# Gates of a hybrid attention layer: seven block products in place of eight, with the sums on GpSimd

## The chip, the cores and the metric

One Trainium2 chip, and of it one core. The metric is the device time of one launch in microseconds. Three runs of the kernel before took 1584.26, 1586.64 and 1588.12 us, median 1586.64.

## What is computed

One inference step of a decoder layer, for a prompt of 528 tokens (16 meta tokens and 512 others) and 8 sample sequences of 8 new tokens with 4096 past tokens each. All is float32. The 528 + 64 = 592 tokens are normed to `h` and projected; two attention branches follow, a latent one and a sparse one whose keys an indexer picks; each branch is gated:

```python
h = rms_norm(x, lw['norm1_g'])
gate_a, gate_b = h @ w_in[:, 3176:4200], h @ w_in[:, 4200:5224]     # 1024 columns each
o = (jax.nn.sigmoid(gate_a) * jnp.einsum('blv,vd->bld', mla_o, lw['w_br_a'])
     + jax.nn.sigmoid(gate_b) * jnp.einsum('blv,vd->bld', dsa_o, lw['w_br_b']))
x = x + jnp.einsum('bld,de->ble', o, lw['w_o'])
```

(The second line puts the slices of the combined input projection in short form.) A gated MLP with a short convolution and a last norm follow.

## The kernel before

The program is written engine by engine: each engine has its own list of instructions in order, and semaphores tie them (`tick` counts an event up, `upto` gives the count to wait for). Nothing is planned at run time, so an engine that waits holds back everything behind it in its list.

**Stages.** Input projections in units of one token tile (128 tokens, the last 80): index queries, latents, queries, `qb`, `kb`, `vb` (keys and values of the sparse branch). Then the gates. Then the *latent stage* for the 8 sample sequences (`pe_latent`, `act_latent`, `dve_latent`), the prompt's attention, the branch outputs and the MLP. Tokens lie in columns, 592 of them: `hT` holds `h` turned, 8 blocks of 128 features.

**The gates.** There are 16 tiles of 128 gate columns (`gate_tiles`). For each one `pe_unit` (L735) makes 16 matmuls: 8 feature blocks for columns 0 to 375 into one PSUM bank, 8 for columns 376 to 591 into the next. ScalarE applies the sigmoid out of PSUM, one activation for the first bank (L529) and three for the second (L531), and SP stores the tile to a scratch tensor in DRAM (L1009); the gates come back later. Four banks go round. The weights are four chunks of 2 MB (`g0` to `g3`, 512 columns each) in a ring of two, loaded by SP (L472): `g2` and `g3` go out when the chunk in their place has been used. Every float32 matmul and weight load appears as two records in the trace.

**What runs beside the gates.** *VectorE* is one chain. It picks the best 256 past keys of each sample query with rounds of MAX8, FIND_INDEX8 and MATCH_REPLACE8 over 2056 scores (L1291 to L1295). Then `find_rows` (L1300 to L1348) turns picked positions into row numbers of the paged caches: for each of 31 pages, a TENSOR_SCALAR (L1324) and a TENSOR_TENSOR (L1325) on 64 x 256 numbers, and similar steps. Then `dve_own_masks` (L1425 to L1462) makes the masks of two prompt tiles by rounds of MAX8 and MATCH_REPLACE8 (L1429, L1430) and counts `own_masks` up. `act_latent`, ScalarE's list for the latent stage, begins with waits for the end of the gates (`phase_a_done`) and for `own_masks`; TensorE's transposes of the latent stage go through ScalarE's copies (L813). *TensorE* and *ScalarE* do a few products and ReLUs for the prompt's index scores between the gate tiles (`pe_own_index`, `act_own_index`, tiles 2, 3, 4 and 8). *GpSimd* issues the first indirect load of `kpe` and waits for the end of the gates; then it issues the loads of latents (L987) and of key rows (L1985), which VectorE multiplies with the queries (L1957). *SP* stores the tiles, and after the second one waits for the end of the picks to move half of them between partitions.

**The MLP's up-projection** already has the form that the change gives the gates: seven products of 296 columns (L2283), sums of weight blocks by GpSimd (`sum_weights`, L2582 to L2588), and beside them VectorE's joins of products (L2669, one input in PSUM) and its convolution (L2707 to L2712, inputs in SBUF).

The lines that the steps below touch:

```python
def act_latent(act):
    phase_a_done(act)
    act.wait_ge(sem("own_masks"), upto("own_masks"))
...
elif i <= NPG:
    p = i - 1
    link(dve.tensor_scalar(hit[q], page_f[q], float(p), pages_f[q, p:p + 1], ALU.is_equal, ALU.mult))
    link(dve.tensor_tensor(phys[q], phys[q], hit[q], ALU.add))
```

Of the kernel before, what the change touches and what calls it, by code (L numbers as in the profile page):

```python
# [22 lines left out]
KD = D // 128  # L23
# [36 lines left out]
    "product": "keysT_used ffn_product late_product piece_used index_dots index_new_dots wcol_dots weighed index_new_weighed latent_dots scored_p branch_dots out_dots up_done new_dots",  # L60
    "turn_out": "turned_act sturn_out pturn_out sel_out state_out conv_turned_out conv_w_out "
                "o_s_out v_sums_out ffn_copied y_copied",
    "squared": "x_squared c_squared x2_squared y_squared",
    "root": "x_root c_root x2_root y_root",
    "exped": "exped_p sel_exped",
# [73 lines left out]
def trunk(nc, I, O, scratch, events):  # L139
    ctx = ExitStack()  # L140
    with ctx:
# [42 lines left out]
        A = Region(mem, K.at, 53200)  # L184
        hT = A.take(KD, NCOL)
        ckvT = A.take(2, NCOL)
        w_ring = A.take(2, 4608)
# [5 lines left out]
        ta, tb = A.take(512), A.take(512)  # L193
        gkv = A.take(KVL)
        wuk = A.take(2, 512)

# [44 lines left out]


        TAIL, SAMP = slice(512, 528), slice(528, NCOL)
        SECOND = [(slice(UP_A, 512), slice(0, 512 - UP_A)), (SAMP, slice(512 - UP_A, 576 - UP_A)),
                  (TAIL, slice(576 - UP_A, UP_B))]
        s_sel, head_max, head_sum = S2.take(H, 128 + NS), S2.take(8), S2.take(8)


# [32 lines left out]
        G = Region(mem, heads_at, 53200)  # L281
        G.at = A.at - 1024 - KVL - 1024 - 3 * 512 - 5 * 128 - 5 * 288 - 2 * QL
        relu_4 = G.take(2, NP)
        G.take(2 * QL + 5 * 288 - 2 * NP)
        fold4, own_16 = G.take(128), G.take(16)
        G.take(5 * 128 - 144)
        relu_1 = G.take(H, 256)
        G.take(512 + KVL)
# [89 lines left out]
        units += [("gt", i) for i in range(len(gate_tiles))]  # L378
        gate_out = ckvT
        banks, before = {}, {}  # L380
        user, n = [None] * 4, 0
        for u in units:
            banks[u], before[u] = [], []
            for _ in range({"cq": 2, "uq": 2, "wt": 0, "gt": 2}.get(u[0], 1)):
# [68 lines left out]
        def load_w(sp, name):  # L453
# [15 lines left out]
            else:  # L469
                at = {"c0": 0, "c1": 512, "g0": C_GA, "g1": C_GB, "g2": C_GA + 512, "g3": C_GB + 512}.get(name)  # L470
                at = chunk_at[name][0] if at is None else at
                sp.dma_start(dst, w[:, :, at:at + 512]).then_inc(sem(f"w_{name}_in"), tick(f"w_{name}_in", name, by=16))  # L472

        def store_rows(gp, src, to_p, to_s, m, name):
            tp = rows2(to_p[0, 0])
            if m < 4:
                gp.dma_start(tp[128 * m:128 * m + 128, :], src).then_inc(
                    sem(f"stored_{name}_p" + (str(m) if name == "kb" else "")),
                    tick(f"stored_{name}_p" + (str(m) if name == "kb" else ""), m, by=16))
            else:  # L480
                gp.dma_start(tp[512:528, :], src[NS:NS + 16]).then_inc(
                    sem(f"stored_{name}_p" + (str(m) if name == "kb" else "")),
                    tick(f"stored_{name}_p" + (str(m) if name == "kb" else ""), m, by=16))
                gp.dma_start(rows3(to_s[0]), src[0:NS]).then_inc(sem(f"stored_{name}_s"), tick(f"stored_{name}_s", m, by=16))

        def act_unit(act, u):
            kind, m = u
            if kind in ("qi", "uq", "qb", "kb", "wt"):
                return
            b = banks[u]  # L490

            act.wait_ge(sem("product"), upto("product", *u))
            if kind == "sm":
# [13 lines left out]
            elif kind == "kn":  # L507
                act.copy(kT[0:64, 2 * m, 0:512], PS[0:64, b[0], :])
                act.copy(kT[0:64, 2 * m + 1, 0:512], PS[64:128, b[0], :]).then_inc(
                    sem("unit_act"), tick("unit_act", *u))  # L510
            elif kind == "kl":
                for par in range(2):
                    ins = act.copy(kT[0:64, par:H:2, 512:528],
                                   PS[64 * par:64 * par + 64, b[0], 0:64].rearrange("p (h n) -> p h n", h=4))
                ins.then_inc(sem("unit_act"), tick("unit_act", *u))
            elif kind == "ql":
                act.copy(ql_s[:, m, :].rearrange("p (b h t) -> p h b t", b=NB, h=H),
                                PS[:, b[0], :].rearrange("p (h b t) -> p h b t", h=H, b=NB)).then_inc(
                    sem("unit_act"), tick("unit_act", *u))
            elif kind == "vm":  # L520
                r = slice(0, 128 if m < 4 else 16)
                act.copy(vm[r, m, :], PS[r, b[0], :]).then_inc(sem("unit_act"), tick("unit_act", *u))
            elif kind == "vb":
                r = slice(0, TW[m])
                act.copy(vb[r, m, :], PS[r, b[0], :]).then_inc(sem("unit_act"), tick("unit_act", *u))
            elif kind == "gt":
                if m >= 2:
                    act.wait_ge(sem(f"gates_stored{m % 2}"), upto(f"gates_stored{m % 2}", m - 2))
                act.activation(gate_out[:, m % 2, 0:UP_A], PS[:, b[0], 0:UP_A], ACT.Sigmoid)  # L529
                for to, at in SECOND:  # L530
                    ins = act.activation(gate_out[:, m % 2, to], PS[:, b[1], at], ACT.Sigmoid)  # L531
                ins.then_inc(sem("unit_act"), tick("unit_act", *u))

        def act_turn(act, key):
            kind, m, j = key
# [119 lines left out]
        def wait_unit_read(pe, u):  # L655
# [10 lines left out]
            else:  # L666
                pe.wait_ge(sem("unit_act"), upto("unit_act", *u))

        def pe_unit(pe, u):
            kind, m = u  # L670
            for v in before[u]:
                if v:
                    wait_unit_read(pe, v)
# [50 lines left out]
            elif kind == "vm":  # L724
                pe.wait_ge(sem("wuv_in"), upto("wuv_in", 0))
                cols = token_cols(m) if m < 4 else slice(LAST, LAST + 16)
                n = 128 if m < 4 else 16
                ins = groups(0, wuv, 2, ckvT, 512)
            elif kind == "gt":
                name = f"g{m // 4}"  # L730
                pe.wait_ge(sem(f"w_{name}_in"), upto(f"w_{name}_in", name))
                at = 128 * (m % 4)
# [47 lines left out]
        def gates_done(eng):  # L780

            for i in range(2):
                eng.wait_ge(sem(f"gates_stored{i}"), upto(f"gates_stored{i}", len(gate_tiles) - 2 + i))

        def phase_a_done(eng):

            eng.wait_ge(sem("product"), upto("product", "gt", len(gate_tiles) - 1))
            eng.wait_ge(sem("unit_act"), upto("unit_act", "gt", len(gate_tiles) - 1))
# [214 lines left out]
        def sp_gates(sp):  # L1003
            for b in range(NB):
                sp.dma_start(pages_q[8 * b:8 * b + 8, :], I["page_table"][b].partition_broadcast(8)).then_inc(
                    sem("tables_in"), tick("tables_in", by=16))
            for i, (j, ft) in enumerate(gate_tiles):
                sp.wait_ge(sem("unit_act"), upto("unit_act", "gt", i))
                sp.dma_start(scratch["gates"][:, j, ft, :], gate_out[:, i % 2, :]).then_inc(  # L1009
                    sem(f"gates_stored{i % 2}"), tick(f"gates_stored{i % 2}", i, by=16))  # L1010
                if i in (3, 7):
                    load_w(sp, f"g{i // 4 + 2}")
                if i == 1:
# [38 lines left out]
        def pe_latent(pe):  # L1052
# [12 lines left out]
            def dots(b):  # L1065
# [6 lines left out]
                for k in range(4):  # L1072
# [3 lines left out]
                        close(b - 2)  # L1076

                    if b == 0 and k == 0:
                        wait_unit_read(pe, ("gt", len(gate_tiles) - 1))
# [1805 lines left out]
        def _(gp):  # L2885
# [17 lines left out]
            for kind in ("kb", "vb"):  # L2903
                if kind == "vb":
                    gp.wait_ge(sem("heads_stored"), upto("heads_stored"))
                    for n in range(2):
                        gp_latent_load(gp, n)
                for m in range(NTILE):
                    if kind == "kb":
                        gp.wait_ge(sem("b_roped"), upto("b_roped", kind, m))  # L2910
                        src, names = tok[:, units_tok[(kind, m)]], ("new_k_p", "new_k_s")
                    else:
                        gp.wait_ge(sem("unit_act"), upto("unit_act", kind, m))
# [21 lines left out]
        def _(act):  # L2935
# [8 lines left out]
            for i, u in enumerate(units + [None]):  # L2944
# [1 line left out]
                    act_turn(act, ("sm", 4, 0))  # L2946
                    act_index(act)
                if u and u[0] == "gt":
                    act_own_index(act, u[1])
                if u:  # L2950
                    act_unit(act, u)
                if i and u != ("cq", 0):
# [58 lines left out]
        def _(pe):  # L3011
# [41 lines left out]
            for i, u in enumerate(units + [None]):  # L3053
# [2 lines left out]
                    unit_turns(("sm", 4))  # L3056
                    pe_index(pe)
                if u and u[0] == "gt":
                    pe_own_index(pe, u[1])
                if u:  # L3060
                    pe_unit(pe, u)
                if i == 1:
# [98 lines left out]
```

## Time and profile before

| | |
|---|---|
| median of three runs | 1586.64 us |
| the profiled execution | 1590.6 us, of it the span 1588.8 us |
| TensorE busy | 1512.6 us, 95% |
| VectorE busy | 978.7 us, 62% |
| ScalarE, GpSimd busy | 433.1 us, 430.4 us, 27% each |
| granted TensorE clock, mean | 0.978 of full speed |
| gates on TensorE (L735) | 129.0 us in 512 records |

Times in the profile are microseconds from the start of the span. Busy times of engines overlap, so they don't add to the span. "Idle before" names the time that an engine stood still ahead of an instruction, and what ended it.

### The profile page before, as it was taken

Reading aid. Unit: us, or ns where it says so; the run is one execution under the profiler, and the core shown is the slowest. Engines: PE = TensorE matmul, PEld = TensorE weight load, DVE = VectorE, ACT = ScalarE, POOL = GpSimd, SP = SyncE. Lnnn points to the kernel's source line nnn. Section 1 sums busy time; section 2 is a strip of 40 time slices with the busy share of each in tenths; the row PEclk is TensorE's granted clock in tenths of the full one; section 3 lists DMA queues with packets and bytes.
Section 4 is the critical chain, followed back from the end, with each engine's and each line's share of the span. In section 5 each row is a group of like instructions: output and inputs, shape, how many; then the busy total and the mean of one; then the engine's idle time right before and its main releaser. Section 6 shows DMA issues by size and latency. Waiting matters only on the chain.

```text
span 1588.8 us, 22098 instructions
## 1 busy us (share of the span) xinstructions
PE 1512.6 (95%) x8569; PEld 979.2 (62%) x8569; DVE 978.7 (62%) x1744; ACT 433.1 (27%) x1151; POOL 430.4 (27%) x420
## 2 busy tenths in 40 slices
PE   5999999999999979999988999999999999999996
PEld 3554455344677746666564666745777777777774
DVE  3436799999999297887747745313545445484223
ACT  2131323001111345545457645011111212110002
POOL 1100000001000477667457761020333333300000
PEclk9989998999999999999999999999999999999998
DMA  6531033024330578878877872530212222142201
GB/s 172 200 120 64 12 108 126 28 81 192 121 136 39 210 227 316 282 277 329 249 235 206 306 223 75 203 110 0 78 58 77 80 80 80 50 136 73 78 0 60
DMA packets 93509, 218.40 MB, mean 137 GB/s; under 512 B 13274, under 2 KB 48878, under 8 KB 89422
## 3 DMA queue, kind: packets, MB, share of 16 engines
q0 software_dynamic: 26864, 116.66, 21.3%
q1 hardware_dynamic: 66542, 100.33, 19.3%
q8 instruction: 69, 1.13, 0.3%
q14 instruction: 34, 0.28, 0.1%
HBM read 199.99 MB, written 16.84 MB: 136 GB/s over the span
## 4 chain that ended last, share of the span: by engine, by line
PE 79%; issue 8%; DVE 6%; DMA 3%; ACT 2%; POOL 1%; SPq 0%; DVEq 0%; POOLq 0%; ACTq 0%
PE PS L2283 19%; PE PS L684 13%; PE PS L2364 10%; PE PS L2215 4%; PE PS L803 4%; PE PS L1153 4%; PE PS L1087 3%; PE PS L705 2%; PE PS L1747 2%; PE PS L735 2%; PE PS L2190 2%; PE PS L1629 2%; PE PS L1729 1%; PE PS L3021 1%; PE PS L837 1%
## 5 line engine op out<-in xcount | busy, mean ns | idle before, releaser
L2283 PE MATMUL PS<-mem 128*128 128x296 f32 x1232 | 309.5, 412 | 0.6 <-DVE mem L2669 0.6
L2283 PEld LDWEIGHTS PS<-mem 128*128 128x128 f32 x1232 | 231.7, 189 | 75.9 <-issue 1.2
L684 PE MATMUL PS<-mem 128*128 128x512 f32 (+3 forms) x580 | 235.7, 562 | 0.0
L1985 POOL DMA_INDIRECT mem<-in_cache_dsa_k,mem x128 | 138.5, 1082 | 146.0 <-issue 135.0
L684 PEld LDWEIGHTS PS<-mem 128*128 128x128 f32 (+1 forms) x580 | 101.0, 187 | 121.1 <-issue 120.9
L2364 PE MATMUL PS<-mem 128*128 128x296 f32 x616 | 155.9, 412 | 0.7 <-issue 0.7
L1985 POOL DMA_INDIRECT mem<-in_cache_dsa_v,mem x128 | 124.3, 971 | 74.2 <-PE PS L1729 36.7
L2364 PEld LDWEIGHTS PS<-mem 128*128 128x128 f32 x616 | 115.6, 189 | 38.0 <-issue 1.1
L735 PE MATMUL PS<-mem 128*128 128x216 f32 (+1 forms) x512 | 129.0, 412 | 0.0
L2669 DVE TENSOR_TENSOR mem<-mem,PS 128x296 f32<-128x296 f32 x88 | 40.6, 462 | 138.3 <-PE PS L2283 137.1
L735 PEld LDWEIGHTS PS<-mem 128*128 128x128 f32 x512 | 94.9, 189 | 33.8 <-ACT mem L531 0.7
L2582 POOL TENSOR_TENSOR mem<-mem 128x512 f32<-128x512 f32 x22 | 28.4, 1290 | 312.5 <-PE PS L2283 235.1
L803 PE MATMUL PS<-mem 128*128 128x128 f32 (+1 forms) x714 | 96.1, 291 | 13.2 <-ACT mem L813 7.0
L813 ACT COPY mem<-PS 128x512 f32<-128x512 f32 (+1 forms) x192 | 93.7, 600 | 50.0 <-PE PS L803 48.9
L1957 DVE TENSOR_TENSOR mem<-mem 128x1024 f32<-128x1024 f32 x64 | 78.5, 1226 | 44.3 <-DMA mem<-in_cache_dsa_k,mem 27.7
L803 PEld LDWEIGHTS PS<-mem 128*128 128x128 f32 (+1 forms) x714 | 83.4, 149 | 29.1 <-issue 9.9
L1960 DVE TENSOR_REDUCE mem<-mem 128x16 f32<-128x1024 f32 x64 | 78.2, 1222 | 2.2
L1291 DVE MAX8 mem<-mem 128x8 f32<-128x2056 f32 x32 | 73.7, 2304 | 0.9
L1293 DVE FIND_INDEX8 mem<-mem 128x8 uint32<-128x2056 f32 x32 | 73.4, 2294 | 0.0
L1295 DVE MATCH_REPLACE8 mem<-mem 128x2056 f32<-128x2056 f32 x32 | 73.1, 2284 | 0.0
L2215 PE MATMUL PS<-mem 128*128 128x512 f32 (+1 forms) x160 | 69.5, 592 | 0.0
L1087 PE MATMUL PS<-mem 128*64 128x512 f32 x256 | 64.0, 610 | 0.0
(357 smaller groups left out, 2041.2 us busy)
## 6 DMA issues: line engine op xcount, KB each, us to landing
mem<-in_w_in SPq DMA_DIRECT2D x10, 2048.0 KB, 8.2
mem<-in_w_ffn_g SPq DMA_DIRECT2D x11, 1024.0 KB, 5.4
mem<-in_w_ffn_u SPq DMA_DIRECT2D x11, 1024.0 KB, 5.4
mem<-in_w_ffn_d SPq DMA_DIRECT2D x8, 1408.0 KB, 9.1
tmp_gates<-mem SPq DMA_DIRECT2D x16, 296.0 KB, 2.1
mem<-tmp_gates SPq DMA_DIRECT2D x16, 296.0 KB, 4.3
mem<-in_w_o SPq DMA_DIRECT2D x2, 2048.0 KB, 10.5
mem<-in_x_prompt SPq DMA_DIRECT2D x6, 512.0 KB, 12.3
```

Of the source, the lines that this page charges most:

```text
L684: ins = pe.matmul(PS[0:n, b[bank], out_at:out_at + width], left[:, k, cols], w[:, k, at:at + width], start=k == 0, stop=k == k_range - 1)
L735: ins = pe.matmul(PS[:, bank, 0:c.stop - c.start], w_view(name)[:, k, at:at + 128], hT[:, k, c], start=k == 0, stop=k == KD - 1)
L803: ins = pe.transpose(bank[0:w, n, 0:k], src, ident[0:k, 0:k])
L813: act.copy(dst, src).then_inc(sem("sturn_out"), tick("sturn_out", key))
L1087: ins = pe.matmul(PS[64 * u:64 * u + 64, k % 2, :], q2[f], latT(("c", b, k, u, f)), start=f == 0, stop=False, skip_group_check=True)
L1291: link(dve.max(top, pick_scores))
L1957: dve.tensor_tensor(k, k, q_tok2.unsqueeze(1).to_broadcast([128, 2, 512]), ALU.mult).then_inc(sem("k_used"), tick("k_used", q))
L1960: dve.tensor_reduce(dots_k[:, :, 2 * q:2 * q + 2].rearrange("p h t -> p t h"), rows[:, q % 5, :].rearrange("p (t h d) -> p t h d", t=2, h= ...
L1985: gp.indirect_dma_start(rows[:, q % 5, 512 * f:512 * f + 512], None, pool_rows, bass.IndirectOffsetOnAxis(ap=kq_no[:, 2 * q + f:2 * q + f ...
L2215: ins = pe.matmul(PS[0:TW[m], 4 + 2 * (m % 2) + n, :], o_mixT[:, k, token_cols(m)], w_out[:, n, k, :], start=k == 0, stop=k == KD - 1)
L2283: ins = pe.matmul(PS[:, ffn_bank(mat, i), 0:HT], left[:, k, :], right[:, k, :], start=i in (1, 5, 6) and k == 0, stop=i in (2, 3, 4) and k ...
L2364: ins = pe.matmul(PS[:, late_bank(q, i), 0:HT], left[:, p, :], right[:, p, :], start=i in (1, 3, 6) and p == 0, stop=i in (2, 4, 5) and p ...
```

## The change

The 16 gate tiles become 8 pairs. For a pair, the 8 feature blocks are split into two halves of four, the two tiles are the two column blocks of a 2 x 2 block matrix of weights, and the 592 tokens are two halves of 296. A 2 x 2 block product by seven products in place of eight is made of sums of weight blocks, sums of token blocks, and sums of products. GpSimd makes the token sums once (four of 128x1184, three of them ahead of the value projections' stores, the fourth behind them), four weight sums of 128x512 for each pair, one pair ahead, and five sums of products ("joins") of 128x296 for each pair. Since GpSimd doesn't read PSUM here, ScalarE first copies products to SBUF; products 2, 4 and 3 accumulate in the banks of 1, 7 and 5 after those were copied. A pair takes three banks of the four. Two weight blocks and one token block are overwritten by their sums. The own-index pieces 2g and 2g+1 go ahead of pair g and behind its second product. GpSimd's first `kpe` load goes behind the third pair. Cut to its core:

```diff
+        def gp_token_sum(gp, i):
+            h11, h12, h21, h22 = h_blocks
...
+            out, one, other = {1: (g_t1, h12, h11), 2: (g_t2, h22, g_t1), 3: (g_t3, h22, h12), 4: (h12, h21, g_t2)}[i]
+            gp.tensor_tensor(out, one, other, ALU.subtract).then_inc(sem("t_summed"), tick("t_summed", i))
+
+        def gp_gate_sum(gp, g, i):
+            w, at = w_view(f"g{g // 2}"), 256 * (g % 2)
+            w11, w12 = w[:, 0:4, at:at + 128], w[:, 4:8, at:at + 128]
+            w21, w22 = w[:, 0:4, at + 128:at + 256], w[:, 4:8, at + 128:at + 256]
...
+            out, one, other, op = {3: (s3, w11, w21, ALU.subtract), 1: (w21, w21, w22, ALU.add),
+                                   2: (s2, w21, w11, ALU.subtract), 4: (s4, w12, s2, ALU.subtract)}[i]
+            gp.tensor_tensor(out, one, other, op).then_inc(sem("g_summed"), tick("g_summed", g, i))
+
+        def gp_gate_join(gp, g, key, kept_no, out, one, other):
+            gp.wait_ge(sem("gate_kept"), upto("gate_kept", g, kept_no))
+            gp.tensor_tensor(out, one, other, ALU.add).then_inc(sem("gate_joined"), tick("gate_joined", g, key))
+
+        def gp_gates(gp, g):
+            gp_gate_join(gp, g, 6, 6, g_six, g_six, g_one)
+            if g + 1 < NG:
+                gp_gate_sum(gp, g + 1, 3)
+                gp_gate_sum(gp, g + 1, 1)
+            gp_gate_join(gp, g, 7, 7, g_seven, g_seven, g_one)
+            gp.wait_ge(sem("gate_joined"), upto("gate_joined", g, 7))
+            gp_gate_join(gp, g, 22, 5, g_seven, g_seven, g_five)
+            if g + 1 < NG:
+                gp_gate_sum(gp, g + 1, 2)
+                gp_gate_sum(gp, g + 1, 4)
+            gp_gate_join(gp, g, 21, 4, g_four, g_four, g_one)
+            gp_gate_join(gp, g, 12, 3, g_three, g_three, g_six)
...
-                act.activation(gate_out[:, m % 2, 0:UP_A], PS[:, b[0], 0:UP_A], ACT.Sigmoid)
...
+        def act_gates(act, g):
+            def keep(i, dst):
+                act.wait_ge(sem("product"), upto("product", "gt", g, i))
+                act.copy(dst, gate_bank(g, i)).then_inc(sem("gate_kept"), tick("gate_kept", g, i))
...
+        def pe_gates(pe, g):
...
+            for i, left, right in ((1, w11, h11), (6, s2, g_t2), (5, w21, g_t1), (7, s3, g_t3), (2, w12, h21),
+                                   (4, w22, h12), (3, s4, h22)):
...
+                else:
+                    pe.wait_ge(sem("gate_kept"), upto("gate_kept", g, {7: 6, 2: 1, 4: 7, 3: 5}[i]))
+                if i in (6, 5, 7, 3):
+                    pe.wait_ge(sem("g_summed"), upto("g_summed", g, {6: 2, 5: 1, 7: 3, 3: 4}[i]))
...
+                for k in range(4):
+                    ins = pe.matmul(gate_bank(g, i), left[:, k, :], right[:, k, :], start=i in (1, 6, 5) and k == 0,
+                                    stop=i in (2, 4, 3) and k == 3, skip_group_check=True)
...
-                for bank, c in ((b[0], slice(0, UP_A)), (b[1], slice(UP_A, NCOL))):
-                    for k in range(KD):
-                        ins = pe.matmul(PS[:, bank, 0:c.stop - c.start], w_view(name)[:, k, at:at + 128], hT[:, k, c],
-                                        start=k == 0, stop=k == KD - 1)
...
+            for g in range(NG):
+                for slot in (1, 0):
...
+                    sp.dma_start(scratch["gates"][:, j, ft, :], gate_out[:, slot, :]).then_inc(
+                        sem(f"gates_stored{slot}"), tick(f"gates_stored{slot}", g, by=16))
+                if g in (1, 3):
+                    load_w(sp, f"g{g // 2 + 2}")
...
+                    for i in (1, 2, 3):
+                        gp_token_sum(gp, i)
...
-            gp_kpe_load(gp, 0)
+            gp_token_sum(gp, 4)
+            for g in range(NG):
+                gp_gates(gp, g)
+                if g == 2:
+                    gp_kpe_load(gp, 0)
```

## Rows read from the trace of the kernel before

**Rows 1.** The page, part 1: busy time, share of the span, instructions.

```profile
PE 1512.6 (95%) x8569; PEld 979.2 (62%) x8569; DVE 978.7 (62%) x1744; ACT 433.1 (27%) x1151; POOL 430.4 (27%) x420
```

**Rows 2.** Busy time by stretches of the gate stage; last PEclk, DMA share, GB/s.

```profile
396.00:426.00 30.00, 30.00 (x145) 20.62 (x144) 29.66 (x22) 6.75 (x20) 1.07 (x2) 1.00 0.27 97
426.00:469.00 43.00, 43.00 (x176) 31.42 (x175) 37.87 (x108) 5.37 (x24) 0.99 (x1) 1.00 0.37 127
469.00:520.00 51.00, 51.00 (x207) 38.14 (x206) 47.98 (x124) 5.11 (x24) 0.00 (x0) 1.00 0.17 67
520.00:530.00 10.00, 10.00 (x48) 7.92 (x47) 0.00 (x0) 1.35 (x6) 0.00 (x0) 1.00 0.08 30
```

**Rows 3.** Waits, 395 to 531 us: total us, times, longest.

```profile
DVE mem L1468 <- ACT mem L531: 10.8, 1, 10.8
```

**Rows 4.** Timeline of the gate stage: start, duration, engine, line, operation.

```profile
428.63 0.28 DVE L1309 CAST mem<-mem 64x256 f32<-64x256 uint32 x1 [1.56 <-DMA mem<-mem]
...
468.92 0.22 DVE L1348 COPY mem<-mem 64x128 f32<-64x128 f32 x1
...
519.60 0.29 DVE L1460 TENSOR_TENSOR mem<-mem 128x128 f32<-128x128 f32 x1
...
529.89 0.47 ACT L531 ACTIVATE mem<-PS 128x136 f32<-128x136 f32 x3
530.43 4.99 ACT L813 COPY mem<-PS 128x512 f32<-128x512 f32 x10
```

**Rows 5.** The page, part 5: products of the up-projections and of the gates.

```profile
L2283 PE MATMUL PS<-mem 128*128 128x296 f32 x1232 | 309.5, 412 | 0.6 <-DVE mem L2669 0.6
...
L735 PE MATMUL PS<-mem 128*128 128x216 f32 (+1 forms) x512 | 129.0, 412 | 0.0
```

**Rows 6.** Single lines of the up-projections: durations in ns, min/median/max.

```profile
L2582 POOL TENSOR_TENSOR mem<-mem x22: 1265/1274/1656, 1038.2 to 1386.3; 128x512 f32<-128x512 f32 x22
...
L2712 DVE SCALAR_TENSOR_TENSOR mem<-mem x44: 277/279/1295, 1133.1 to 1411.8; 128x64 f32<-128x64 f32 x44
...
L2708 DVE TENSOR_SCALAR mem<-mem x22: 300/303/1266, 1132.1 to 1409.7; 128x64 f32<-128x64 f32 x22
...
L2707 DVE TENSOR_SCALAR mem<-mem x22: 549/1179/1584, 1131.6 to 1409.3; 128x528 f32<-128x528 f32 x22
...
L2669 DVE TENSOR_TENSOR mem<-mem,PS x88: 453/462/466, 1116.8 to 1415.7; 128x296 f32<-128x296 f32 x88
```

**Rows 7.** The page, part 6: KB each, us from issue to landing.

```profile
mem<-in_w_in SPq DMA_DIRECT2D x10, 2048.0 KB, 8.2
```

**Rows 8.** VectorE's costliest lines, 428 to 470 us: busy us, mean ns.

```profile
L1325 DVE TENSOR_TENSOR mem<-mem 64x256 f32<-64x256 f32 x31 | 13.0, 419 | 1.1
L1324 DVE TENSOR_SCALAR mem<-mem 64x256 f32<-64x256 f32 x31 | 10.7, 346 | 1.1
```

**Rows 9.** Timelines of VectorE and GpSimd in the up-projections, 1133 to 1140 us.

```profile
1133.42 0.77 DVE L2710 SCALAR_TENSOR_TENSOR mem<-mem 128x528 f32<-128x528 f32 x1
1134.11 1.29 DVE L2712 SCALAR_TENSOR_TENSOR mem<-mem 128x64 f32<-128x64 f32 x1
...
1138.46 1.27 DVE L2708 TENSOR_SCALAR mem<-mem 128x64 f32<-128x64 f32 x1
...
1133.66 1.66 POOL L2582 TENSOR_TENSOR mem<-mem 128x512 f32<-128x512 f32 x1 [3.49 <-PE PS L2283]
...
1138.10 1.57 POOL L2588 TENSOR_TENSOR mem<-mem 128x512 f32<-128x512 f32 x1
```

**Rows 10.** Timelines and one stretch of the latent stage's start.

```profile
556.25 1.23 DVE L1957 TENSOR_TENSOR mem<-mem 128x1024 f32<-128x1024 f32 x1 [3.81 <-DMA mem<-in_cache_dsa_k,mem]
...
582.15 1.97 PE L803 MATMUL PS<-mem 128*128 128x128 f32 x16
...
584.27 1.84 POOL L987 DMA_INDIRECT mem<-in_cache_mla_ckv,mem  x1 [0.30 <-issue]
...
596.32 6.52 PE L803 MATMUL PS<-mem 128*128 128x128 f32 x32 [6.24 <-DMA mem<-in_cache_mla_ckv,mem]
...
597.00:603.00 6.00, 6.00 (x35) 6.00 (x33) 4.84 (x4) 4.07 (x8) 4.78 (x5) 0.57 0.97 398
```

More of the change, by code:

```diff
@@ L192, in trunk @@
         tok = A.take(3, 512)
-        ta, tb = A.take(512), A.take(512)
+        ta = A.take(512)
+        tb_at = A.at
+        tb = A.take(512)
         gkv = A.take(KVL)
@@ L383, in trunk @@
             banks[u], before[u] = [], []
-            for _ in range({"cq": 2, "uq": 2, "wt": 0, "gt": 2}.get(u[0], 1)):
+            for _ in range({"cq": 2, "uq": 2, "wt": 0, "gt": 3}.get(u[0], 1)):
                 banks[u].append(n % 4)
@@ L490, in act_unit @@
             b = banks[u]
+            if kind == "gt":
+                act_gates(act, m)
+                return
             act.wait_ge(sem("product"), upto("product", *u))
@@ new lines, in act_gates, with second @@
+        def act_gates(act, g):
+            def keep(i, dst):
+                act.wait_ge(sem("product"), upto("product", "gt", g, i))
+                act.copy(dst, gate_bank(g, i)).then_inc(sem("gate_kept"), tick("gate_kept", g, i))
+            def second(slot, src, last_of_pair=False):
+                for to, at in SECOND:
+                    ins = act.activation(gate_out[:, slot, to], src[:, at], ACT.Sigmoid)
+                if last_of_pair:
+                    ins.then_inc(sem("unit_act"), tick("unit_act", "gt", g))
+            if g == 0:
+                act.wait_ge(sem("heads_stored"), upto("heads_stored"))
+            else:
+                act.wait_ge(sem("gate_joined"), upto("gate_joined", g - 1, 21))
+            keep(1, g_one)
+            if g:
+                act.wait_ge(sem("gate_joined"), upto("gate_joined", g - 1, 12))
+            keep(6, g_six)
+            act_own_index(act, 2 * g + 1)
+            if g:
+                act.wait_ge(sem("gate_joined"), upto("gate_joined", g - 1, 22))
+            keep(5, g_five)
+            if g == 0:
+                wait_stored(act, "vb")
+                act.wait_ge(sem("stored_vb_s"), upto("stored_vb_s", 4))
+            keep(7, g_seven)
+            act.wait_ge(sem("product"), upto("product", "gt", g, 2))
+            if g:
+                act.wait_ge(sem("gates_stored0"), upto("gates_stored0", g - 1))
+            act.activation(gate_out[:, 0, 0:HT], gate_bank(g, 2), ACT.Sigmoid).then_inc(
+                sem("gate_kept"), tick("gate_kept", g, 2))
+            act.wait_ge(sem("gate_joined"), upto("gate_joined", g, 22))
+            if g:
+                act.wait_ge(sem("gates_stored1"), upto("gates_stored1", g - 1))
+            second(1, g_seven)
+            keep(4, g_four)
+            act.wait_ge(sem("gate_joined"), upto("gate_joined", g, 21))
+            act.activation(gate_out[:, 1, 0:HT], g_four, ACT.Sigmoid).then_inc(
+                sem("gate_kept"), tick("gate_kept", g, 21))
+            keep(3, g_three)
+            act.wait_ge(sem("gate_joined"), upto("gate_joined", g, 12))
+            second(0, g_three, True)
@@ L1006, in sp_gates @@
                     sem("tables_in"), tick("tables_in", by=16))
[L1007 to L1013, printed above, removed]
+            for g in range(NG):
+                for slot in (1, 0):
+                    j, ft = gate_tiles[2 * g + slot]
+                    if slot:
+                        sp.wait_ge(sem("gate_kept"), upto("gate_kept", g, 21))
+                    else:
+                        sp.wait_ge(sem("unit_act"), upto("unit_act", "gt", g))
+                    sp.dma_start(scratch["gates"][:, j, ft, :], gate_out[:, slot, :]).then_inc(
+                        sem(f"gates_stored{slot}"), tick(f"gates_stored{slot}", g, by=16))
+                if g in (1, 3):
+                    load_w(sp, f"g{g // 2 + 2}")
+                if g == 0:
                     sp.wait_ge(sem("picks_done"), upto("picks_done"))
@@ L2912, in _ @@
                     else:
+                        if m == 2:
+                            for i in (3, 1, 2, 4):
+                                gp_gate_sum(gp, 0, i)
                         gp.wait_ge(sem("unit_act"), upto("unit_act", kind, m))
```

89 lines of the change are left out of this document (71 added, 18 removed).

## The prediction

> **What bounds the kernel now.** The page's first part shows TensorE busy for 95% of the span [rows 1], so seven products for eight look like a sure gain. An average over stages hides what matters, so I read next the table by stretches of the gate stage. There TensorE has no idle time, but VectorE runs beside it almost without a pause too, up to 520, and only from 520 to 530 does it do nothing [rows 2]. The chain of waits says the same: VectorE's first instruction of the latent stage waits 10.8 us for the last sigmoid [rows 3]. The timeline of the stage gives the marks that I need [rows 4]. After a 1.56 us wait for a transfer, the work on found rows begins at 428.63 and ends with the copy of 468.92. The masks of the own tokens end at 519.60 + 0.29 = 519.9. The last sigmoid starts at 529.89, and ScalarE's first copy of the latent stage comes at 530.43. That copy needs two things, the end of the gates and `own_masks` from VectorE. Today the gates come last, and VectorE's slack is 530.4 - 519.9 = 10.5 us. **So at most 10.5 us of any gain in the gates can be had at that point**, and less if VectorE becomes slower.
>
> **What the change takes from TensorE.** Before: 16 tiles of 16 matmuls, 512 records at 129.0 us. The up-projections already use products of 296 columns, at 309.5 / 1232 = 0.251 us a record [rows 5]. After: 8 pairs x 7 products x 4 matmuls x 2 records = 448 records, 112.5 us. The saving is 16.5 us; the products would end at about 529.5 - 16.5 = 513. A product is 8 records, 2.01 us, and a pair 14.07 us. The own-index matmuls stay, in the same order.
>
> **What it adds.** Per pair, GpSimd does four sums of 128x512 (1.27 us each in the up-projections, [rows 6]) and five joins of 128x296. No join of this size is in the trace: by proportion one is 296/512 x 1.27 = 0.73 us, and it can't exceed 1.27. I take 0.75, as most of the time goes with the elements. That is 4 x 1.27 + 5 x 0.75 = 8.8 us of 14.07, so GpSimd keeps up by itself, and so do ScalarE's copies, which it has time for (5 us of work in 43, [rows 2]). Each join stands two or more products ahead of the product that needs its bank. The three first token sums lie in the value projections, where GpSimd only issues stores; the fourth is needed five products (10 us) into the first pair. I cost all this at nothing on TensorE; without that cover a product would wait a join, under 1 us each.
>
> **What moves in the queues.** SP issues the same stores and loads. Its load of the third weight chunk goes behind the stores of the second pair, at about 428, and lands in 8.2 us [rows 7]; GpSimd first needs it in the fourth pair, at about 446. GpSimd's first `kpe` load now stands behind three pairs, still 70 us ahead of its use. The gathers of key rows stay behind the end of the gates and come 15 us earlier. All of these I cost at nothing.
>
> **What GpSimd's sums do to VectorE.** This decides. The work on found rows is 31 scalar steps of 0.346 us and 31 two-input steps of 0.419 us, 62 of the 108 instructions of that stretch [rows 2, 8], and most of the others are of the same kinds, all SBUF to SBUF. The up-projections show such instructions beside GpSimd's sums, and there the engines do not run together [rows 9]. A GpSimd sum began at 1133.66 while VectorE was busy and took 1.66 us for 1.27. The two-input instruction of 64 columns behind it took 1.29 us for 0.28, ending when the sum ended. At 1138.46 a scalar step took 1.27 us for 0.30. The shapes over the whole run agree: 279 median and 1295 longest, 303 and 1266, and for 528 columns 549 shortest and 1179 median [rows 6]. An instruction with one input in SBUF and one in PSUM stayed at 453 to 466 ns, though many fell on sums [rows 6]. So VectorE loses 1.295 - 0.279 = 1.02 or 1.266 - 0.303 = 0.96, say 1.0 us per sum, and 1.0 - (1.27 - 0.75) = 0.5 us per join. That is 4 x 1.0 + 5 x 0.5 = 6.5 us a pair.
>
> Counted back from 513, six pairs of 14.07 us reach to about 428: the work on found rows falls on the third to the seventh pair. Five pairs cost 32.5 us; by the first join of the eighth pair, at about 503.5, 75 us have passed, 42.5 of them VectorE's, and it needs 40.5. So this work ends at about 502 and not 469. The masks behind it are almost all single-input searches, and only the eighth pair's joins lie beside them: I take no loss. **`own_masks` comes at 519.9 + 32.5 = 552.4**, and ScalarE starts the latent stage there and not at 530.4: +22.0 us, whatever TensorE saved.
>
> The bounds of this price: below, the 528-column step at its median, 1.179 - 0.549 = 0.63 per sum and 0.11 per join, 3.1 us a pair, 15.4 in all, `own_masks` at 535.3 and +4.9. Above, the whole length of each GpSimd instruction, which is a rival below.
>
> **What comes back.** While VectorE is late, GpSimd and the DMA queues are not: the key rows and latents of the first batches lie ready. Before, VectorE waited 3.81 us for a key row at 556.25: that goes. TensorE waited 6.24 us for latents at 596.32 [rows 10], whose load was issued at 584.27 behind gathers that GpSimd had got behind with; between 0 and 6.24 I take 3, since the load still needs a slot that TensorE frees. Against it, TensorE stands idle for some 35 us: after that wait of 6.24 us its granted clock was 0.57 in the next stretch, between its two levels of 1.2 and 2.4 GHz, and 32 transposes took 6.52 us where 16 had taken 1.97. That is 2.6 us more. Sum: -3.8 - 3 + 2.6 = -4.2.
>
> **The forecast:** +22.0 - 4.2 = +17.8 us. The profiled execution took 1590.6 us (span 1588.8), 4 us over the median of the three runs shown, 1586.64; I set the difference on the median: 1586.6 + 17.8 = 1604.4 us.
>
> **The rivals.**
> - *The hold lasts for the whole GpSimd instruction.* Then a pair costs 4 x 1.27 + 5 x 0.75 = 8.8 us, five pairs 44, and as the work on found rows is then not over at the eighth pair, its joins (3.0) add to it: `own_masks` at about 567, +36.6 - 4.2, **1619 us**. Against it, VectorE's blocked rows show 0.96 to 1.02 lost of 1.27, with the start of the instruction already behind it when the sum ends [rows 6, 9]. The Trainium skill states this rule (SBUF — State Buffer, Who interferes with whom): the pair of ports shared by VectorE and GpSimd is held for a full instruction, by two-input and 2-port operations, while other one-input operations do not contend. It speaks against this change, and the row of one SBUF input that stayed at 453 to 466 ns agrees with its second half. Chance 0.12.
> - *VectorE does not lose, GpSimd does.* The sum of 1133.66 gave way as well, 1.66 for 1.27. If in a dense row of short VectorE steps it is always GpSimd that waits, some 0.3 us for each of 9 instructions, a pair needs 8.8 + 2.7 = 11.5 us of 14.07: it still fits. Then `own_masks` stays at 519.9, behind the products at 513, and the stage ends 10.5 us earlier, with the 3.8 us of the key row on top: **1572 us**, faster. It decides if the work on found rows ends before some 479 (469 plus the slack). Against it: all three blocked shapes [rows 6] waited until the sum ended. Chance 0.12.
> - *The loss is at its lower bound*, 15.4 us, and the early transfers give back 4: +4.9 - 4.2, **1587 us**, no change. It needs that most VectorE steps arrive late in a sum, which steps that follow one another without a pause don't. Chance 0.06.
> - That the change does not do what it says (joins that are late, so that TensorE waits and the products end at 530 again) would not alter the forecast: VectorE is later still.
>
> **How the numbers follow.** The forecast has the rest, 0.70. A measurement of this kernel tells about 0.3%, 5 us, from no change. Faster by more: the second rival, 0.12. Within: the third, 0.06. Slower: 0.70 + 0.12 = 0.82. The range runs from the lower bound, 1588, over the whole-length rival with some spread in what comes back, 1622; it leaves out the fast rival and little else.
>
> **What would show it.** In the profile after: products of 128x296 at 0.251 us, some 448 records, ending near 513; GpSimd with 40 joins and 28 sums of weights beside the pairs, several sums over 1.27 us; the scalar and two-input steps on 64x256 with means near twice their 0.346 and 0.419, and longest ones over 1.2; the copy that was at 468.92 near 502; the masks' end near 552; TensorE idle between about 515 and 552 with ScalarE waiting for VectorE; a low granted clock behind it. The forecast is wrong if these steps keep their means, or if ScalarE's first copy comes ahead of 530.

## The result, and the profile after

The changed kernel takes **1606.61 us** (median of four runs, 1605.51 to 1607.16) against 1586.37 us (1584.26 to 1588.12) for the kernel before on the same chip: ratio 1.0116, interval [1.0101, 1.0131]. It is slower. The profiled execution's span went from 1588.8 to 1605.4 us, +16.6.

TensorE does get its work done sooner. The page's part 5 of the changed kernel answers to [rows 5]:

```profile
L810 PE MATMUL PS<-mem 128*128 128x296 f32 x448 | 113.1, 413 | 0.0
```

That is 15.9 us less than the 129.0 of before. But the table by stretches of the changed kernel (columns PE, PEld, DVE, ACT, POOL busy, then granted clock, DMA share, GB/s) shows what stands behind the last product:

```profile
426.00:469.00 43.00, 43.00 (x176) 31.98 (x175) 39.82 (x65) 13.89 (x46) 28.93 (x28) 1.00 0.48 164
469.00:513.80 44.80, 44.80 (x182) 33.83 (x181) 42.58 (x76) 13.66 (x44) 26.00 (x26) 1.00 0.10 41
513.80:550.00 36.20, 1.89 (x17) 1.65 (x15) 34.01 (x91) 1.04 (x4) 13.53 (x14) 0.59 0.63 229
...
552.00:562.00 10.00, 10.00 (x81) 8.34 (x79) 2.27 (x2) 5.03 (x12) 1.89 (x2) 0.84 0.19 54
562.00:572.00 10.00, 10.00 (x83) 6.70 (x82) 2.26 (x7) 5.54 (x11) 0.00 (x0) 0.85 0.01 2
...
614.00:620.00 6.00, 6.00 (x40) 5.11 (x40) 4.90 (x4) 5.05 (x10) 4.78 (x5) 0.82 0.99 411
```

In the stretch from 426 to 469 VectorE is about as busy as in [rows 2], with 65 instructions in place of 108: it does the same kind of work more slowly. From 513.8 to 550 TensorE stands still while VectorE works on. The chain of waits (total, times, longest) names the two links:

```profile
PE PS L946 <- ACT mem L956: 35.9, 1, 35.9
ACT mem L956 <- DVE mem L1608: 35.0, 1, 35.0
```

Before, it was VectorE that waited, 10.8 us, for the last sigmoid [rows 3]. The timeline gives the marks that answer to [rows 4] and [rows 10]:

```profile
428.98 0.29 DVE L1457 CAST mem<-mem 64x256 f32<-64x256 uint32 x1 [1.06 <-DMA mem<-mem]
...
498.96 0.77 DVE L1496 COPY mem<-mem 64x128 f32<-64x128 f32 x1
...
513.78 1.91 PE L946 MATMUL PS<-mem 128*128 128x128 f32 x16
...
550.20 0.29 DVE L1608 TENSOR_TENSOR mem<-mem 128x128 f32<-128x128 f32 x1
...
550.90 3.23 ACT L956 COPY mem<-PS 128x512 f32<-128x512 f32 x6 [34.96 <-DVE mem L1608]
...
574.14 1.23 DVE L2105 TENSOR_TENSOR mem<-mem 128x1024 f32<-128x1024 f32 x1
...
613.26 5.11 PE L946 MATMUL PS<-mem 128*128 128x128 f32 x32 [5.90 <-DMA mem<-in_cache_mla_ckv,mem]
```

The work on found rows runs from 428.98 to 499.73, 70.75 us (before: 428.63 to 469.14, 40.51 us). `own_masks` comes at 550.49 (519.89), and ScalarE starts the latent stage at 550.90 (530.43): +20.5 us. In these two executions the kernel is 3.9 us quicker than before from there to the end (16.6 - 20.5). But the profiled execution of the kernel before lay 4.2 us above the median of its runs (1590.6 against 1586.37), the one after only 0.6 above. By the medians the change costs 20.2 us, about as much as the start moved, so it is not shown that anything comes back behind the start.

The steps of the found rows themselves, VectorE's costliest lines in 428 to 515 us (busy us, mean ns), beside [rows 8]:

```profile
L1473 DVE TENSOR_TENSOR mem<-mem 64x256 f32<-64x256 f32 x31 | 26.5, 853 | 1.1
L1472 DVE TENSOR_SCALAR mem<-mem 64x256 f32<-64x256 f32 x31 | 21.9, 707 | 1.1
...
L1490 DVE TENSOR_REDUCE mem<-mem 64x1 f32<-64x256 f32 x8 | 3.3, 411 | 0.3
```

Both kinds of step doubled; the reduction beside them, one input and one number out per row, stayed at 411 ns (412 before). Put the timelines of VectorE and GpSimd side by side (443 to 451 us; L529 is a join, L525 two sums):

```profile
443.13 0.42 DVE L1473 TENSOR_TENSOR mem<-mem 64x256 f32<-64x256 f32 x1
...
447.94 0.79 DVE L1472 TENSOR_SCALAR mem<-mem 64x256 f32<-64x256 f32 x1
448.76 1.38 DVE L1473 TENSOR_TENSOR mem<-mem 64x256 f32<-64x256 f32 x1
450.17 1.25 DVE L1472 TENSOR_SCALAR mem<-mem 64x256 f32<-64x256 f32 x1
...
447.53 1.04 POOL L529 TENSOR_TENSOR mem<-mem 128x296 f32<-128x296 f32 x1 [1.75 <-ACT mem L608]
448.54 2.73 POOL L525 TENSOR_TENSOR mem<-mem 128x512 f32<-128x512 f32 x2
```

In these rows about one VectorE step gets through per GpSimd instruction. During two sums (2.73 us) two steps take 1.38 + 1.25 us that need 0.42 + 0.35 by themselves: 0.93 lost per sum. The join of 447.53 ends at 448.57, and the step of 447.94 just behind it, at 448.73: 0.44 lost. Between GpSimd's instructions, as at 443.13, a step takes its usual time again.

### The profile page after: what moved, and what is told of

Read it like the earlier page. It is cut to its first block, busy times and chain, and to the rows that moved or that the text cites. A ratio compares the mean times of both kernels' runs of the same rounds, so it can differ in the third digit from the quotient of the medians.

```text
span 1605.4 us, 22161 instructions
## 1 busy us (share of the span) xinstructions
PE 1498.8 (93%) x8505; PEld 970.1 (60%) x8505; DVE 1010.5 (63%) x1744; ACT 453.8 (28%) x1199; POOL 514.9 (32%) x496
## 4 chain that ended last, share of the span: by engine, by line
PE 72%; DVE 19%; DMA 3%; issue 2%; POOL 2%; ACT 1%; SPq 0%; DVEq 0%; ACTq 0%
PE PS L2431 19%; PE PS L835 11%; PE PS L2512 9%; PE PS L2363 4%; PE PS L946 4%; PE PS L1235 3%; PE PS L1301 3%; PE PS L856 2%; DVE mem L1443 2%; DVE mem L1441 2%; PE PS L1895 2%; DVE mem L1439 2%; PE PS L2338 2%; POOL mem L2133 2%; DVE mem L1473 2%
## 5 line engine op out<-in xcount | busy, mean ns | idle before, releaser
L2431 PE MATMUL PS<-mem 128*128 128x296 f32 x1232 | 309.5, 412 | 0.6 <-DVE mem L2817 0.6
L2431 PEld LDWEIGHTS PS<-mem 128*128 128x128 f32 x1232 | 231.8, 189 | 75.8 <-issue 1.1
L2512 PE MATMUL PS<-mem 128*128 128x296 f32 x616 | 155.8, 412 | 0.7 <-issue 0.7
L2512 PEld LDWEIGHTS PS<-mem 128*128 128x128 f32 x616 | 115.6, 189 | 37.9 <-issue 1.1
L810 PE MATMUL PS<-mem 128*128 128x296 f32 x448 | 113.1, 413 | 0.0
L810 PEld LDWEIGHTS PS<-mem 128*128 128x128 f32 x448 | 84.3, 189 | 27.8 <-issue 1.2
```

What stands on the lines that cost most here:

```text
L810: ins = pe.matmul(gate_bank(g, i), left[:, k, :], right[:, k, :], start=i in (1, 6, 5) and k == 0, stop=i in (2, 4, 3) and k == 3, skip_gr ...
L2431: ins = pe.matmul(PS[:, ffn_bank(mat, i), 0:HT], left[:, k, :], right[:, k, :], start=i in (1, 5, 6) and k == 0, stop=i in (2, 3, 4) and k ...
L2512: ins = pe.matmul(PS[:, late_bank(q, i), 0:HT], left[:, p, :], right[:, p, :], start=i in (1, 3, 6) and p == 0, stop=i in (2, 4, 5) and p ...
```

## The experiments

The line numbers shift by a few lines from kernel to kernel; the operations are the same. "Start" is ScalarE's first copy of the latent stage.

**1. Sums and joins of two columns.** From the third pair on, GpSimd's instructions keep their places and their waits, but work on 2 columns.

```diff
         def gp_gate_sum(gp, g, i):
...
+            if g >= 2:
+                out, one, other = (v[:, :, 0:2] for v in (out, one, other))
...
         def gp_gate_join(gp, g, key, kept_no, out, one, other):
...
+            if g >= 2:
+                out, one, other = (v[:, 0:2] for v in (out, one, other))
```

> The changed kernel, but from the third pair on GpSimd's sums of weights and its joins work on 2 columns each in place of 128 and 296 (the rest of those sums is not computed). Products, copies, waits and queues stay. My theory (VectorE's steps on found rows are held by GpSimd's sums): those steps return to means near 0.35 and 0.42 us, the found rows end near 471 in place of 499.7, own_masks near 522 in place of 550.5, ScalarE's first copy of the latent stage comes right behind it, and the time is 1574 to 1580 us. Rival (the loss comes from TensorE's long stop, from what was moved in the queues, or from the form of the products): the time stays within 5 us of 1606.

Measured: 1578.7 us (1573.41 to 1583.91), ratio to the kernel before 0.9946 [0.9927, 0.9964]. VectorE's lines (428 to 515 us), then the marks of the timeline:

```profile
L1477 DVE TENSOR_TENSOR mem<-mem 64x256 f32<-64x256 f32 x31 | 13.2, 424 | 1.1
L1476 DVE TENSOR_SCALAR mem<-mem 64x256 f32<-64x256 f32 x31 | 10.7, 346 | 1.1
```

and

```profile
428.48 0.29 DVE L1461 CAST mem<-mem 64x256 f32<-64x256 uint32 x1 [1.04 <-DMA mem<-mem]
...
469.01 0.22 DVE L1500 COPY mem<-mem 64x128 f32<-64x128 f32 x1
...
520.44 3.23 ACT L960 COPY mem<-PS 128x512 f32<-128x512 f32 x6 [5.62 <-DVE mem L1612]
```

The steps are back, the found rows take 40.75 us (428.48 to 469.23; before 40.51), and the start comes ahead of before. So the loss lies in the amount of GpSimd's work, not in the new order, the waits, the three banks or ScalarE's copies. Even now VectorE comes last at the start: of the 15.9 us that TensorE saves, 10.0 show there (530.43 - 520.44), close to the 10.5 us of slack that VectorE had before.

**2. and 3. Sums alone, joins alone.** In one kernel only the joins work on 2 columns, in the other only the sums (one of the two edits above in each).

> The changed kernel, but from the third pair on GpSimd's joins work on 2 columns (the rest of the joins is not computed); the sums of weights are whole. Prediction's price of 1.0 us a sum: five pairs lose 20 us, the found rows end near 490, own_masks near 541. Rival, held for the whole instruction of 1.27 us: own_masks near 546. Rival, only the step that is under way is held (0.63 us a sum): near 533.

> The changed kernel, but from the third pair on the sums of weights work on 2 columns (the rest of them is not computed); the joins are whole. Price of 0.5 us a join: five pairs lose 12.5 us less what two joins in a row save, own_masks near 532. Held for the whole join of 0.81 us: near 540. At 0.11 us a join: near 523. The losses of this run and of the run with whole sums should add to the 30.6 us of the changed kernel if the price goes by the instruction.

Measured, one run each: 1590.65 us with the sums whole, 1584.99 with the joins whole. The timelines give the first and last step of the found rows and the start of the latent stage, the lines GpSimd's instructions beside the found rows. Sums alone:

```profile
427.19 0.29 DVE L1459 CAST mem<-mem 64x256 f32<-64x256 uint32 x1 [0.88 <-DMA mem<-mem]
...
482.14 0.22 DVE L1498 COPY mem<-mem 64x128 f32<-64x128 f32 x1
...
533.54 3.23 ACT L958 COPY mem<-PS 128x512 f32<-128x512 f32 x6 [20.02 <-DVE mem L1610]
```

and, over the found rows,

```profile
L525 POOL TENSOR_TENSOR mem<-mem 128x512 f32<-128x512 f32 x16 | 20.9, 1304 | 0.6
```

Joins alone:

```profile
427.86 0.29 DVE L1459 CAST mem<-mem 64x256 f32<-64x256 uint32 x1 [1.04 <-DMA mem<-mem]
...
475.61 0.73 DVE L1498 COPY mem<-mem 64x128 f32<-64x128 f32 x1
...
528.40 3.23 ACT L958 COPY mem<-PS 128x512 f32<-128x512 f32 x6 [13.58 <-DVE mem L1610]
```

and

```profile
L531 POOL TENSOR_TENSOR mem<-mem 128x296 f32<-128x296 f32 x16 | 13.7, 857 | 29.4 <-ACT mem L610 29.2
```

The found rows start up to 1.3 us earlier here than in experiment 1, so their lengths are compared and not their ends. With sums alone they take 55.17 us (427.19 to 482.36), with joins alone 48.48 (427.86 to 476.34), against 40.75. So 16 sums cost 14.4 us, 0.90 each, and 16 joins 7.7 us, 0.48 each. Per instruction that is some 0.4 us less than GpSimd's own time (1.30 and 0.86), about the length of one VectorE step. At these prices the 20 sums and 25 joins beside the found rows of the changed kernel come to 20 x 0.90 + 25 x 0.48 = 30 us, and there the rows took 70.75 - 40.75 = 30.0 us more: the price goes by the instruction.

Both expectations put the loss too high (20 us for the sums, `own_masks` near 532 for the joins; ScalarE started at 528.40). They multiplied by the instructions of five pairs, but work that is held less is over sooner and meets fewer of them, 16 of each kind. That the sums alone end near the 533 of the rival with 0.63 us a sum is chance: it counted 20 sums, and at 0.63 the 16 would have cost 10.1 us.

**4. The kernel before, with the sums added.** GpSimd adds numbers in spare memory beside the 16 plain tiles, from the fourth tile on as many and as wide for two tiles as the change makes for a pair; nobody uses the sums. The gates and everything else stay.

```diff
+            for g in range(2, 8):
+                gp.wait_ge(sem("unit_act"), upto("unit_act", "gt", 2 * g - 1))
+                for i, n in enumerate((296, 512, 512, 296, 296, 512, 512, 296, 296)):
...
+                        gp.tensor_tensor(spare[i % 2][:, 0:n], spare[2][:, 0:n], spare[3][:, 0:n], ALU.add).then_inc(
+                            sem("spare_summed"), tick("spare_summed", g, i))
```

> The kernel before, whole, with GpSimd adding numbers in spare memory that nobody reads: behind each second gate tile from the fourth on, four sums of 512 and five of 296 columns as a pair has them (behind the last one the five alone). TensorE keeps its eight products. My theory: VectorE loses some 6 us in each period of 16 us, the found rows end near 494 and own_masks near 545, behind the end of the gates at 530, so ScalarE starts the latent stage near 545 and the time is 1596 to 1603 us, though nothing that TensorE does has changed. Rival (the sums alone do no harm): 1586 us, own_masks near 520.

Measured: 1600.27 us (1599.22 to 1603.0), ratio 1.0088 [1.0071, 1.0105]. VectorE's lines, then the marks of the timeline:

```profile
L1325 DVE TENSOR_TENSOR mem<-mem 64x256 f32<-64x256 f32 x31 | 22.5, 726 | 1.1
L1324 DVE TENSOR_SCALAR mem<-mem 64x256 f32<-64x256 f32 x31 | 21.2, 685 | 1.1
```

and

```profile
428.97 0.29 DVE L1309 CAST mem<-mem 64x256 f32<-64x256 uint32 x1 [1.56 <-DMA mem<-mem]
...
492.72 0.22 DVE L1348 COPY mem<-mem 64x128 f32<-64x128 f32 x1
...
544.11 3.23 ACT L813 COPY mem<-PS 128x512 f32<-128x512 f32 x6 [13.41 <-DVE mem L1460]
```

GpSimd's additions by themselves, without one change to the gates, make the kernel before slower by 13 to 14 us: the found rows take 63.97 us (428.97 to 492.94), 23.5 more than before, and VectorE, not the gates, decides the start. Beside them lie 16 sums and 20 joins, 24 us at the prices of experiments 2 and 3. With experiment 1 this shows the cause from both sides.

**5. Fills in place of sums.** From the third pair on, sums and joins become fills of the same blocks with zeros: GpSimd writes as much as the changed kernel and reads nothing (the gates of those pairs lack their sums). A fill is also shorter: 0.53 us for 128x512 and 0.35 for 128x296, at the median.

```diff
+            if g >= 2:
+                gp.memset(out, 0.0).then_inc(sem("g_summed"), tick("g_summed", g, i))
+                return
```

> From the third pair of feature tiles on, GpSimd's weight sums and joins are replaced by filling the same output block with zeros: as many GpSimd instructions with the same outputs, which write memory and read none of it, so the gate outputs of those pairs lack their sums. My theory (what holds VectorE is the traffic of GpSimd's two operands in the memory both share): the two-input steps of the found rows (64x256, 418 ns by themselves) stay near 418 ns beside a fill, or lengthen much less than the 853 ns mean of the changed kernel; the one-input 2x steps (346 ns) may lengthen. If both stay, the found rows end near 470 us (469.2 with two-column sums and joins) and ScalarE's latent stage starts near 522. Rival (any long GpSimd instruction holds VectorE, whatever it reads): both steps lengthen alike, by the fill's whole time or near it; the found rows then end later than 475 and the latent start lies above 526. Middle: only the one-input steps are held, the two-input ones not; the found rows then end at 472 to 478 and ScalarE starts at 524 to 530.

Measured, one run: 1577.13 us. The two lines alone (ns min/median/max),

```profile
L1479 DVE TENSOR_TENSOR mem<-mem x31: 417/418/420, 431.9 to 459.5; 64x256 f32<-64x256 f32 x31
...
L1478 DVE TENSOR_SCALAR mem<-mem x31: 345/347/1049, 430.8 to 459.2; 64x256 f32<-64x256 f32 x31
```

then the timelines of VectorE and GpSimd, and the start:

```profile
426.41 0.29 DVE L1463 CAST mem<-mem 64x256 f32<-64x256 uint32 x1 [1.04 <-DMA mem<-mem]
...
444.85 0.56 DVE L1478 TENSOR_SCALAR mem<-mem 64x256 f32<-64x256 f32 x1
445.45 0.42 DVE L1479 TENSOR_TENSOR mem<-mem 64x256 f32<-64x256 f32 x1
445.90 0.71 DVE L1478 TENSOR_SCALAR mem<-mem 64x256 f32<-64x256 f32 x1
...
445.21 1.25 POOL L526 MEMSET mem<- 128x512 f32 x2
...
469.36 0.22 DVE L1502 COPY mem<-mem 64x128 f32<-64x128 f32 x1
...
521.10 3.23 ACT L962 COPY mem<-PS 128x512 f32<-128x512 f32 x6 [8.22 <-DVE mem L1614]
```

The two-input step of 445.45 lies wholly within the two fills of 445.21 to 446.46 and takes 0.42 us as ever, and all 31 such steps stay within 420 ns; the scalar steps of 444.85 and 445.90 stretch to 0.56 and 0.71. So the two kinds are held by different things: the scalar step also by an instruction that only *writes*, the two-input step not. That it is the *reading* of a sum that holds the two-input step fits these rows, but no run had GpSimd read one operand only. The end at 469.58 lies in the theory's range because the found rows began some 2 us earlier here: they took 43.17 us, 2.4 more than in experiment 1, and 2.0 of these are the 31 scalar steps (mean 410 ns for 346). So the steps are those of the expectation's middle case, at a smaller cost; that any long GpSimd instruction would hold both kinds has fallen. The Trainium skill (SBUF — State Buffer, Who interferes with whom) says that a VectorE instruction with two SBUF inputs contends with a GpSimd instruction that reads SBUF and not with one that only writes it, while `tensor_scalar` in its 2-port modes contends; these rows agree with both halves.

**6. Seven products only where VectorE doesn't care.** Pairs 3 to 5, beside the found rows, as eight plain products of 296 columns; pairs 1, 2 and 6 to 8 by seven. The sums for pair 6 wait for the end of the found rows, and the fourth token sum gets memory of its own, since the plain pairs need the token block that the change overwrites.

```diff
+        SEVEN = (0, 1, 5, 6, 7)
...
+                if g and g - 1 not in SEVEN:
+                    gp.wait_ge(sem("fold_out"), upto("fold_out", ("f", 4, 0)))
...
+            if g not in SEVEN:
+                for j, (x, lefts, rights) in enumerate((("a", (w21, w22), (h11, h21)), ("b", (w21, w22), (h12, h22)),
+                                                        ("c", (w11, w12), (h11, h21)), ("d", (w11, w12), (h12, h22)))):
```

Three runs, which differ only in where the four blocks of the fourth token sum lie (and in the third one block of weight sums). In the first two, two blocks lay over the samples' value rows of the sparse branch, so that part of the samples' outputs is computed from other numbers; the second run's expectation blames the samples' latents, wrongly, since moving that block left those outputs as they were. The third has the whole computation.

> The kernel complete, with the seven products only where VectorE is not at its chain of two-input steps: pairs 1, 2 and 6 to 8 by seven products, pairs 3 to 5 (beside the found rows) by eight plain products of 296 columns without sums or joins; the sums for pair 6 wait until the found rows are done, and the fourth token sum lies in memory of its own, so that the plain pairs find the tokens unchanged. My theory (the loss comes only from GpSimd's sums and joins beside the found rows): the found rows end near 470 us, as in the run with two-column sums and joins (469.2), own_masks ends near 521; the gates' products take three pairs by 15 us for 40 us more than seven-product pairs would have saved (3 x 8 products of 0.413 us = 9.9 us later, plus the wait for pair 6's sums), so they end at 521 to 528, and ScalarE's latent stage starts at 522 to 529: 1576 to 1584 us, faster than the kernel before (1586.4) and than the changed one (1606.6). Rival (a seven-product pair costs the stage behind it also when its sums miss the found rows, by the 128x532 searches or by the transfers): ScalarE's start stays at 530 or later and the time at 1586 or more.

> The run before with one block of the fourth token sum moved: there its second block lay over the new latents of the samples, which later steps read, so that the samples' outputs were computed from overwritten numbers; here the block has memory of its own and the whole computation is done. The same instructions otherwise, so both theories expect the time of the run before: 1578 to 1583 us, ratio 0.994 to 0.997 of the kernel before, the found rows ended near 470 us, own_masks near 524 and the gates' products near 520. If the time were back at 1586 or above, the gain had hung on the overwritten numbers (other picks, other gathered rows) and not on where the sums lie.

> The two runs before, with every block of the fourth token sum in memory that nothing else uses any more: moving the second block alone had not been enough, since the third and fourth lay over the last tile of the branch's value rows, which the samples' branch reads after the gates. Here all outputs are computed from the reference's numbers. The instructions and their order are the same, so the time is expected to be the same: 1578 to 1583 us, ratio 0.994 to 0.997 of the kernel before, found rows ended near 470 us, own_masks near 524, the gates' products near 520. If it came back to 1586 or above, the gain of the two runs before had hung on the overwritten rows.

Measured: 1580.58 us, ratio 0.9954 [0.9939, 0.9969]; 1580.5 us, 0.9955 [0.9941, 0.9968]; and, with the whole computation, **1581.11 us** (1579.37 to 1583.4), ratio 0.9954 [0.9941, 0.9968] to the kernel before. Of that third kernel VectorE's lines (428 to 515 us), then the marks of the timeline:

```profile
L1526 DVE TENSOR_TENSOR mem<-mem 64x256 f32<-64x256 f32 x31 | 13.0, 418 | 1.1
L1525 DVE TENSOR_SCALAR mem<-mem 64x256 f32<-64x256 f32 x31 | 10.7, 346 | 1.1
L1655 DVE SCALAR_TENSOR_TENSOR mem<-mem 128x256 f32<-128x256 f32 x7 | 7.3, 1044 | 0.2
```

and

```profile
469.52 0.22 DVE L1549 COPY mem<-mem 64x128 f32<-64x128 f32 x1
...
519.58 1.91 PE L999 MATMUL PS<-mem 128*128 128x128 f32 x16
...
526.18 3.23 ACT L1009 COPY mem<-PS 128x512 f32<-128x512 f32 x6 [4.43 <-DVE mem L1661]
```

This version beats both kernels, by 0.46% and, by the two ratios, 1.6%. The steps keep their length, the gates end about 10 us ahead of before (519.58 for 529.31, TensorE's first transposes), and the start comes 4.2 us sooner (530.43 - 526.18). By the medians the kernel is 7.7 us shorter; no run says whether the other 3.4 lie behind the start or in the spread of the executions. The start could come sooner still: GpSimd's sums and joins of 500 to 507 now fall on seven two-input instructions of the masks (L1655), 1044 ns each where they took 486 before, 3.9 us in all. So the masks end at 525.8 and not at the expected 521, and VectorE is again what the start waits for.

## Why the prediction came out as it did

- **TensorE's saving**: 113.1 us and products ended near 513.8, against 112.5 and 513. The cover held: TensorE has no idle time from 426 up to there.
- **GpSimd's load**: a join takes 0.81 us when undisturbed, not 0.75; the sums are as taken. No product waits for either.
- **The price on VectorE**, the step that decides: 1.0 a sum and 0.5 a join were taken from rows of another stage. Measured separately they are 0.90 and 0.48; in the changed kernel five pairs cost 30.2 us for 32.5, and the found rows began 0.35 us later. They ended at 499.7 (502 predicted), `own_masks` came at 550.5 (552.4), and the start moved by 20.5 us (22.0). The sign, the place and the count of instructions were right, the price some 8% high.
- **What comes back** is the step that isn't borne out. -4.2 us were forecast; the two profiles give -3.9, but the medians -0.3 (20.2 - 20.5). In experiment 4 likewise the start moved by 13.7 us and the median by 13.4. VectorE's wait of 3.81 us for the key row did go: the product that had it begins at 574.14 without a wait, 23.2 us behind the start for 25.8. *The 3 us off the latent wait did not come*: it is 5.90 us for 6.24, and 4.8 to 6.9 in every kernel profiled. The reason given failed, as GpSimd did not stay ahead. It stood still for VectorE twice:

```profile
554.58 0.94 POOL L2133 DMA_INDIRECT mem<-in_cache_dsa_k,mem  x1 [20.27 <-DVE mem L2108]
...
574.28 1.91 POOL L2133 DMA_INDIRECT mem<-in_cache_dsa_k,mem  x1 [17.51 <-DVE mem L2108]
```

So the load of those latents went out at 602.18, 51.3 us behind the start, where before it was 53.8 (584.27). The clock's +2.6 did not come as priced either. TensorE's granted clock was 0.84 and 0.85 in the twenty microseconds behind its stop of 36 us, where before it was 0.96 and 0.87 in the same part of the stage; but behind the latent wait it was 0.82, where before it was 0.57 [rows 10], so those 32 transposes took 5.11 us for 6.52. Counted from the start, they ended after 67.5 us for 72.4; in the other kernels it was 67.3 to 70.5.

- **The sum.** 1604.4 us were forecast and 1606.61 measured. The start moved by 1.5 us less than forecast, and by the medians 3.9 less came back: that the sum is so near is in part luck, as the two errors offset each other.
- **The rivals.** A hold for the whole instruction would have put `own_masks` at 567: two sums of 2.73 us cost VectorE 1.86, as a step still runs in each of them, and over the found rows 16 sums of 1.30 us cost 0.90 each. That GpSimd gives way instead is seen only in small parts: its 20 sums beside the found rows average 1.36 us for 1.27, and its 25 joins 0.88 for 0.81. The lower bound of 15.4 us is half of what came.

## What to carry to other kernels

Where two engines must both finish before a stage can end, the gain of one is capped by the slack of the other: here 10.5 us of VectorE's slack capped the gain, and a loss of 30 us used it up. Before giving GpSimd elementwise work, look at what VectorE does in that very stretch. Here its searches and reductions kept their times beside GpSimd's sums (in experiment 6 a MAX8 over 532 columns took 718 ns, as before), while dense rows of two-input and scalar steps in SBUF lost 0.9 us per 128x512 sum and 0.5 per 128x296 join. Leaving the three pairs beside those rows at eight products, without sums or joins, turned a loss of 1.2% into a gain of 0.5%.

## What the runs showed of the hardware that was not expected

The prediction priced the held steps as one class, and they are not. Beside GpSimd's two-input sums both kinds of step doubled (419 to 853 ns, 346 to 707), beside its fills only the scalar one lengthened (mean 410 ns, the longest 1049) and the two-input one stayed within 420 ns. The reduction kept 411 ns beside sums.
